# Selection stage of a product-key retrieval kernel: order of the first keys, scores, dots and turns

**Profile.** How to read it: one execution, slowest core, us unless ns; L and a number is a source line. 1 busy time by engine, 2 the same in 40 slices (tenths; PEclk the granted TensorE clock), 3 DMA queues, 4 the chain that set the end, 5 groups by cost and what they waited for, 6 DMA issues and landing times. The chain is left out here.

```text
span 4281.4 us, 59232 instructions
## 1 busy us (share of the span) xinstructions
PE 3868.6 (90%) x22235; PEld 3652.5 (85%) x22235; DVE 2980.8 (70%) x6134; ACT 1675.9 (39%) x3004; POOL 1532.7 (36%) x976
## 2 busy tenths in 40 slices
PE   5978699997999899999898688999998998999997
PEld 5966598997999899998895465989988998999997
DVE  7872336899888788887412823357998886888883
ACT  4531033342777333333311511323336774333332
POOL 1200133776333333332320211337773333333332
PEclk8985799999999999999998797999999999999998
DMA  2110124887888999997120321238877889999972
GB/s 100 40 33 23 59 79 139 281 287 229 305 307 314 348 355 356 355 354 246 50 74 27 139 79 40 74 121 270 283 255 276 315 300 343 355 355 355 356 267 77
DMA packets 407763, 922.96 MB, mean 216 GB/s; under 512 B 27288, under 2 KB 200152, under 8 KB 403129
## 3 DMA queue, kind: packets, MB, share of 16 engines
q1 hardware_dynamic: 310712, 566.85, 38.4%
q0 software_dynamic: 96768, 352.36, 23.4%
HBM read 799.55 MB, written 119.55 MB: 215 GB/s over the span
## 5 line engine op out<-in xcount | busy, mean ns | idle before, releaser
L199 PE MATMUL p1e_y_ps<-p1e_w,p1e_v_parts 128*128 128x416 f32 x3072 | 582.5, 352 | 16.0 <-DVE p1e_w L182 16.0
L199 PEld LDWEIGHTS p1e_y_ps<-p1e_w,p1e_v_parts 128*128 128x128 f32 x3072 | 576.7, 188 | 21.8 <-issue 16.3
L199 PE MATMUL p0e_y_ps<-p0e_w,p0e_v_parts 128*128 128x416 f32 x3072 | 581.9, 351 | 14.0 <-DVE p0e_w L182 14.0
L199 PEld LDWEIGHTS p0e_y_ps<-p0e_w,p0e_v_parts 128*128 128x128 f32 x3072 | 576.1, 188 | 19.8 <-issue 14.3
L199 PE MATMUL p0s_s_ps<-p_xn,p0s_u_parts 128*128 128x416 f32 x1824 | 352.9, 355 | 5.9 <-POOL p0s_u_parts L182 5.8
L199 PE MATMUL p1s_s_ps<-p_xn,p1s_u_parts 128*128 128x416 f32 x1824 | 352.1, 355 | 5.9 <-POOL p1s_u_parts L182 5.8
L199 PEld LDWEIGHTS p0s_s_ps<-p_xn,p0s_u_parts 128*128 128x128 f32 x1824 | 346.0, 191 | 9.2 <-POOL p0s_u_parts L182 7.2
L199 PEld LDWEIGHTS p1s_s_ps<-p_xn,p1s_u_parts 128*128 128x128 f32 x1824 | 345.4, 191 | 9.1 <-POOL p1s_u_parts L182 7.2
L2400 POOL DMA_INDIRECT p1e_fetched<-peer_v_dram,p_row_v x160 | 214.3, 1339 | 377.9 <-DVE p1e_total L2443 347.3
L2400 POOL DMA_INDIRECT p0e_fetched<-peer_v_dram,p_row_v x160 | 212.7, 1329 | 379.2 <-DVE p0e_total L2443 348.6
L199 PE MATMUL p1g_s_ps<-p_xn,p1g_u_parts 128*128 128x416 f32 x1248 | 249.5, 356 | 7.7 <-DVE p1g_u_parts L182 7.7
(11 more groups left out here) (699 smaller groups left out, 8174.2 us busy)
## 6 DMA issues: line engine op xcount, KB each, us to landing
p0s_ut<-peer_ut_dram SPq DMA_DIRECT2D x76, 512.0 KB, 4.7
p1s_ut<-peer_ut_dram SPq DMA_DIRECT2D x76, 512.0 KB, 4.5
p0v_vt<-peer_v_dram SPq DMA_DIRECT2D x32, 1024.0 KB
p0v_grid<-peer_v_dram SPq DMA_DIRECT2D x32, 1024.0 KB
p1v_vt<-peer_v_dram SPq DMA_DIRECT2D x32, 1024.0 KB
p1v_grid<-peer_v_dram SPq DMA_DIRECT2D x32, 1024.0 KB, 15.4
p0g_ut<-peer_ut_dram SPq DMA_DIRECT2D x52, 512.0 KB, 10.8
gates<-p0v_grid SPq DMA_DIRECT2D x13, 2048.0 KB, 7.9
```

The costliest lines, as they stand in the source:

```text
L199: last = pe.matmul(out(a), weights(wp).bitcast(F32R), moving(xp, a).bitcast(F32R), start=start and m == 0, stop=stop and m == len(PRODUCTS ...
```

**Old kernel.**

| what | before |
|---|---|
| median of three runs | 4285.32 us (4277.39 to 4288.79) |
| the profiled execution's own time | 4283.51 us |
| its span | 4281.4 us |
| TensorE matmul busy | 3868.6 us (90%) |
| VectorE busy | 2980.8 us (70%) |
| ScalarE busy | 1675.9 us (39%) |
| GpSimd busy | 1532.7 us (36%) |
| selection stage of layer 0, first score to last turn | 661.3 to 1064.7 us |
| selection stage of layer 1, first score | 2818.5 us |
| VectorE busy, 820 to 900, 900 to 980, 980 to 1045 us | 74.82, 77.51, 62.99 us |
| TensorE busy in the same stretches | 76.39, 76.48, 61.60 us |

**Computes.**

```python
def one(xi):
    q = (xi @ wq).reshape(blk, PEER_HEADS, 2, PEER_QDIM // 2)
    s = jnp.einsum('nhcd,hckd->nhck', q, keys).astype(jnp.float32)
    top_s, top_i = lax.top_k(s, PEER_TOPK)
    cand_s = (top_s[:, :, 0, :, None] + top_s[:, :, 1, None, :]).reshape(...)
    cand_i = (top_i[:, :, 0, :, None] * N_KEYS + top_i[:, :, 1, None, :]).reshape(...)
    sel_s, sel_pos = lax.top_k(cand_s, PEER_TOPK)
    idx = jnp.take_along_axis(cand_i, sel_pos, axis=-1)
    gate = jax.nn.softmax(sel_s, axis=-1)
    u = jnp.take(u_tab, idx, axis=0)
    act = jax.nn.gelu(jnp.einsum('nhkd,nd->nhk', u, xi).astype(jnp.float32))
    wgt = (gate * act).astype(xi.dtype)
    return jnp.einsum('nhk,nhkd->nd', wgt, jnp.take(v_tab, idx, axis=0))
```

**Modification.** ScalarE splits keys 0 and 1 before it copies the first tile's scores; TensorE computes the second half of those scores after key 0 instead of before it. The keys beside the tiles are dealt as 13, 15, 15, 15, 18 instead of 12, 16, 16, 16, 16. In the second tile VectorE does none of its dots during the first part of the lists, so its first dots come after the pairs are added; the total for each tile is as before. The turns of the second to fourth tile's lists, with the copies behind them, come four keys later in the following tile. Both layers run the same code.

```diff
--- before.py
+++ after.py
@@ -74,7 +74,7 @@
 JB = 4
 NJB = P // JB
 N_KEYS = 128
-KEYS_BY_TILE = (12, 16, 16, 16, 16)
+KEYS_BY_TILE = (13, 15, 15, 15, 18)
 KEYS_SELECT, KEYS_GATES = 76, 52
 KEYS_BY_GATES = (4, 4, 4, 4, 3, 4, 3, 4, 4, 3, 4, 4, 3)
 TILE_COLUMNS = (T - TG, TD + TX - P, TD + TX - 2 * P, TD + TX - 3 * P, 0)
@@ -1904,10 +1904,10 @@
 
                 act.wait_ge(xs_turned, 1)
                 act.activation(x_extra.rearrange("p (c n) -> p c n", n=P), sc[:], ACT.Copy).then_inc(xs_kept, 1)
+                acts.high(act, 0)
+                acts.high(act, 1)
                 keep_scores(0, 0)
                 keep_scores(0, 1)
-                acts.high(act, 0)
-                acts.high(act, 1)
                 for n in range(KEYS_SELECT):
                     o, k = place(n)
                     acts.high(act, n + 2)
@@ -1921,9 +1921,9 @@
                         keep_scores(o + 1, 0)
                     if k == KEYS_BY_TILE[o] - 2 and o + 1 < NT:
                         keep_scores(o + 1, 1)
-                    if k == 4 and o == 2:
+                    if k == 6 and o == 2:
                         keep_extra()
-                    if k == 4 and o >= 2:
+                    if k == 8 and o >= 2:
                         keep(o - 1)
                 keep(NT - 1)
 
@@ -1954,15 +1954,16 @@
                 pe.wait_ge(keys_in, 16)
                 pe.wait_ge(xs_kept, 1)
                 score(0, 0)
-                score(0, 1)
                 for n in range(KEYS_SELECT):
                     o, k = place(n)
                     acts.score(pe, n)
+                    if n == 0:
+                        score(0, 1)
                     if k == KEYS_BY_TILE[o] - 4 and o + 1 < NT:
                         score(o + 1, 0)
                     if k == KEYS_BY_TILE[o] - 2 and o + 1 < NT:
                         score(o + 1, 1)
-                    if k == 3 and o >= 2:
+                    if k == 7 and o >= 2:
                         turn(o - 1)
                 turn(NT - 1)
 
@@ -2015,16 +2016,17 @@
                     for n in range(NQ):
                         dve.max_index(topi[:, n, 0:8], top[:, n, 0:8], work[:, n, :])
                         dve.match_replace(work[:, n, :], top[:, n, 0:8], work[:, n, :], -3e38)
-                        if n % 6 == 5:
+                        if n % 6 == 5 and o >= 2:
                             dots_here(o, 1)
                     dve.drain()
                     for n in range(NQ):
                         dve.max(top[:, n, 8:16], work[:, n, :])
-                    dots_here(o, 1)
+                    if o >= 2:
+                        dots_here(o, 1)
                     dve.drain()
                     for n in range(NQ):
                         last = dve.max_index(topi[:, n, 8:16], top[:, n, 8:16], work[:, n, :])
-                        if n == PH:
+                        if n == PH and o >= 2:
                             dots_here(o, 1)
                     last.then_inc(sc_read, 1)
                     dve.drain()
```

**Outcome.** The edit cost 0.66% of the run time.

With the change the kernel took 4312.44 us (median of 9 runs, 4300.48 to 4323.59) against 4285.32 us before (9 runs): a ratio of 1.0066, 95% interval 1.0054 to 1.0078. It is slower, by about 27 us.

A forecast was written before the change was run, and what follows sets the result against it. The prediction took VectorE to end each layer's selection stage; keys about 4 us ahead would gain 3 to 4 us a layer, about 7 us over both, giving 4278 us, range 4262 to 4288.

The forecast's parts named there:

- VectorE ends the stage: Selection stage, each layer: VectorE, not the nearly full TensorE, ends it; TensorE's last turn of a list waits 14.34 us.
- the 17.9 us row wait: Second tile, VectorE's first fetched row: its longest wait, 17.9 us, mostly moves to the tile's end instead of being gained.
- the twentieth row: Second tile's last fetch, issued beside key 30 instead of 29; the row should land near 826 instead of 829.
- the keys would run about 4 us ahead: Start of the stage: splitting first starts key 0 near 667, not 673.70, less some 3 us for the later scores.
- the forecast's 7 us for both layers: Whole gain expected in the selection stages: 3 to 4 us a layer, about 7 us over both.
- VectorE's later start on the second half of the scores: First tile: VectorE starts the second score half 8 us later, absorbed by its 6.9 us wait for the pick list.
- the turns' later place: Turns of the lists, moved later: frees TensorE, which does not end the stage; no gain was counted.
- The step that failed: From the second tile's end onward: VectorE shows no wait of its own; no lengthening of later tiles was counted.
- The way to a slower time that the prediction named: First tile's later scores push VectorE's row list and every fetch some 4 us back per layer: about 4293 us.

**Why the prediction was wrong.**

The main cause of the 27 us is the new deal of keys, 13, 15, 15, 15, 18: with the whole change but the old deal the kernel took 4264.68 us, 0.9961 of the kernel before, and with the whole change 4312.44 us, 1.0066 of it, so that the deal costs about 45 us. The deal brings ScalarE's wait for VectorE's subtracted scores one key forward in the third tile and two in the fourth, while GpSimd, which fetches table rows by the count of keys, starts one key later. At that wait 32 rows had been fetched and VectorE had used 32 (52 and 52 in the fourth tile); before, 35 and 32, and 55 and 52. While ScalarE waits it splits no key, GpSimd stands on that split, and the next fetch stands behind GpSimd's instruction; in the program's order it cannot go out before VectorE has ended ScalarE's wait. So VectorE, having released ScalarE, pays for the whole round: it waited 10.72 us for a row in the third tile and 9.19 us in the fourth of layer 0, 9.21 and 9.38 us in layer 1. With three more rows in stock, and the new deal kept, those two waits were gone and the kernel took 4282.08 us, the time of the kernel before; with the wait two keys later instead, which also makes 35 and 55 rows, it took 4278.85 us. Those waits do not make up all of the 45 us: the second tile took 97.5 us in both layers with it, and 90.6 and 94.8 us with the whole change but the old deal, where the fetches start one key earlier.

The sum, from the two profiles: the third and fourth tile grew by 9.2 and 8.6 us in layer 0 (90.62 and 88.54 us against 81.43 and 79.92) and by 10.8 and 8.0 us in layer 1 (90.43 and 88.94 against 79.66 and 80.90). That is 36.6 us. The first two tiles, from VectorE's first instruction, shrank by 7.1 us in layer 0 (159.2 us against 166.3) and by 1.1 us in layer 1 (162.8 against 163.9). The difference, 28.4 us, is near the 27 us between the medians; the two profiled executions lie 24.4 us apart.

Point by point:

- That VectorE ends the stage, and TensorE's last turn waits for it, held: the turn waited 13.65 us after and 14.34 us before in layer 0, 12.85 and 13.99 us in layer 1.
- That the 17.9 us row wait would not be gained, but move to the second tile's end because the twentieth row is fetched by the count of keys, held: after the change four of the last five dots of that tile in layer 0 waited 2.57, 2.15, 2.94 and 2.20 us, and the tile took 97.5 us against 100.0 (97.5 in both kernels in layer 1). The first keys alone, with the dots at their old place, gave 4272.51 us; with the dots moved too, 4265.96 us.
- That the keys would run about 4 us ahead was too little. The scores beside key 9 of the first tile started at 712.96 us in layer 0, where key 8's started at 716.96 us before; with 4.52 us for the key between them, and the stage's first score 0.54 us earlier, that is a lead of 8.0 us. In layer 1 it is 5.2 us, counted in the same way. The lead differs because the first key took 4.8 us in layer 0, at a granted clock of 1.00, and 7.6 us in layer 1, mostly at 0.50; before, it took 7.3 us in both. The second tile's end came 7.1 us (layer 0) and 1.1 us (layer 1) earlier after VectorE's first instruction, 8.2 us in all. That this is near the forecast's 7 us for both layers is partly luck, as the lead was larger and less of it was kept.
- That VectorE's later start on the second half of the scores would be absorbed held: it started 3.5 us later in layer 0 and 6.3 us later in layer 1, counted from the first score, and the wait for the pick list shrank from 6.9 us to nothing in layer 0.
- That the turns' later place changes nothing at the end held with the old deal: with the rest of the change the kernel took 4264.68 us with the later turns and 4265.96 us without them. With the new deal it matters: the turns at their old keys gave 4331.41 us, and the trace shows TensorE standing 5.55 us for a list there, which stops the keys, and with them a fetch that VectorE then waits 5.24 us for.
- The step that failed is the one that took the tiles from the third on to be as long as before, because "the rows show VectorE with no wait of its own" there. The third and fourth tile grew by 36.6 us over both layers, a term that the sum did not have. VectorE had no wait there because three rows were in stock when ScalarE stopped the keys. The forecast counted the keys to the twentieth row, found the fetches one key later, and did not count rows and dots at ScalarE's wait in the third and fourth tile.
- The way to a slower time that the prediction named, later scores of the first tile that push the row list back, did not occur: the second tile's first instruction came at 727.89 us after and 731.89 us before in layer 0, and in layer 1 it came 0.7 us earlier after the first score.

**What to carry to other kernels.**

Where one engine issues fetches in step with other work, look at every wait that can stop that work, and count what has been fetched and what has been used at that point: a stock of zero there closes a loop, in which the engine that ends the wait then pays for the whole way to the next fetch. A schedule by count moves with every other count, so a new deal of work must be checked at each such wait, not only at its start and its end. A stretch without waits tells that its buffers sufficed in the old schedule, and not that it will keep its length in a new one.

**What the runs showed of the hardware that was not expected.**

TensorE's clock did not follow the order of the first keys alone. In layer 0 before, TensorE idled 4.49 us ahead of the first key, the granted clock was 0.59 from 675 to 680 us, and that key took 7.3 us. In layer 0 after, it idled 1.10 us, the granted clock was 1.00 from 665 to 670 us, and the key took 4.8 us. But in layer 1 after, with the same order and 1.58 us of idle time, the granted clock was 0.50 from 2830 to 2835 us and 0.64 from 2835 to 2840 us, and the key took 7.6 us, against 7.3 us before. In the other runs with the new order the key took between 4.8 and 7.6 us. So the 2.5 us that layer 0 gained in this execution are not shown to come of the order. A granted clock of 0.50 is the 1.2 GHz level and 1.00 is 2.4 GHz; values between are stretches at both. The Trainium skill's page "TensorE: Matmul & The Clock Gate", Part 1, says that the clock is gated by how busy TensorE has been lately. The rows of after agree: TensorE waited 3.27 us ahead of its first scores, and the granted clock was 1.00 from 655 to 660 us and 0.66 from 660 to 665 us. The rows are of layer 0 before, of layer 0 after, and of layer 1 after (stretch and its length in us, busy time and instructions of PE, PEld, DVE, ACT and POOL, granted clock, DMA share, GB/s):

```profile
675.00:680.00 5.00, 5.00 (x18) 4.79 (x17) 5.00 (x39) 0.00 (x0) 3.31 (x2) 0.59 0.66 224
```

```profile
655.00:660.00 5.00, 1.94 (x16) 1.73 (x16) 0.06 (x1) 1.02 (x1) 0.00 (x0) 1.00 0.65 236
660.00:665.00 5.00, 3.68 (x16) 3.38 (x16) 0.00 (x0) 1.86 (x2) 1.83 (x1) 0.66 0.97 391
665.00:670.00 5.00, 4.43 (x23) 4.40 (x24) 3.27 (x9) 1.16 (x2) 2.89 (x2) 1.00 0.53 162
```

```profile
2830.00:2835.00 5.00, 3.42 (x12) 3.02 (x12) 1.77 (x9) 2.01 (x3) 4.67 (x2) 0.50 0.68 265
2835.00:2840.00 5.00, 5.00 (x19) 4.81 (x19) 0.00 (x0) 0.00 (x0) 0.00 (x0) 0.64 0.36 114
```

```profile
2832.52 7.57 PE L199 MATMUL p1s_s_ps<-p_xn,p1s_u_parts 128*128 128x416 f32 x24 [1.58 <-POOL p1s_u_parts L182]
```
